# A two-block transformer on one core: weights laid out so that a partition's part of a load is one run

## The chip, the cores and the metric

The kernel runs on 1 core of one Trainium2 chip. The metric is device time in microseconds (us) of one execution; lower is better. The core has five engines that run side by side: TensorE (PE in the profile, with its weight loads as PEld), VectorE (DVE), ScalarE (ACT), GpSimd (POOL) and SyncE (SP). SP computes nothing here: it only issues loads. GpSimd issues some as well. The loads are carried out by 16 DMA engines.

## What is computed

256 tokens of width 1024, all in float32, go through two blocks, one after the other.

```python
def reference(...):
    x = first_block(x, p, positions, w_in, ..., w_branch_a, w_branch_b, w_out, w_ple, w_ple_gate, ln_g, ln_b)
    return second_block(x, c_2, positions_2, w_mod_2, b_mod_2, ..., w_sh_down_2, g_final_2)

def first_block(...):
        h = x @ w_in[i]                                   # 1024 x 9216
        ua, va, za, qh, kh, vh, zb, ga, gb = jnp.split(h, IN_OFFSETS, axis=-1)
        ya = ua * sa.reshape(bn, s_len, A_WIDTH) * jax.nn.silu(za)       # spatial gating
        o = diff_attention(q, k, vh.reshape(bn, s_len, B_HEADS, B_V_DIM), lam)
        merged = jax.nn.sigmoid(ga) * (ya @ w_branch_a[i]) + jax.nn.sigmoid(gb) * (yb @ w_branch_b[i])
        mix_out = merged @ w_out[i]
        ple = jax.nn.sigmoid(x @ w_ple_gate[i]) * (p[i] @ w_ple[i])
        x = layer_norm(DEEPNORM_ALPHA * x + mix_out + ple, ln_g[i], ln_b[i])

def second_block(...):
        mod = cond @ w_mod[l] + b_mod[l]                  # 1024 x 6144, cond = silu(c)
        shift_m, scale_m, gate_m, shift_f, scale_f, gate_f = ...
        h = rms_norm_2(x, g_mix_norm[l]) * (1.0 + scale_m) + shift_m
        x = x + gate_m * hybrid_mixer(h, ...)             # two attentions, w_in 1024 x 4008
        h = rms_norm_2(x, g_ffn_norm[l]) * (1.0 + scale_f) + shift_f
        x = x + gate_f * moe_ffn(h, ...)                  # 64 experts, 6 for each token, one shared expert
    return rms_norm_2(x, g_final)
```

An expert is `(silu(x @ gate) * (x @ up)) @ down` with gate and up of 1024 x 256 and down of 256 x 1024, so 1 MB each and 192 MB in all. The dense weights are about 75 MB, the modulation weights 25 MB.

## The kernel before

The program is written engine by engine; each engine's list is in a fixed order, and semaphores tie the lists together. Nothing is reordered when it runs.

**Dense half.** The dense weights come in the order of one list of names (`q0 q1 k0 ... wp0 wp1`). A load of this list takes 512 columns of a matrix and 512 of its 1024 rows: 1 MB into one of five slots of `ring`, as 128 partitions by 4 row blocks by 512 columns. The function `kn` makes the view: partition p gets the rows p, 128 + p, 256 + p and 384 + p of the half, so that its part of the load is four runs of 2 KB, each a full matrix row away from the next. A load is cut into two pieces. For each piece ScalarE makes a rounded copy (`hl`), VectorE the rest (`rlo`), and TensorE multiplies both by the activations, for two halves of the tokens (12 matmuls of 512 columns for a piece). A slot is free for the next load when TensorE has finished with it; SP waits for that (`freed`). The first two loads are cut in halves, between which the quarters of the input `xT` are loaded.

**Modulation.** Beside this, GpSimd makes `cond @ w_mod`, 12 blocks of 512 columns (the order is `in_turn`). A block comes in four quarters of 512 KB, two of them in flight in `mring`, each issued by GpSimd itself (`quarter`). With a quarter GpSimd does two multiplications (`mring`, for the first of a block `macc`) and as many additions into `macc`. TensorE then sums a finished block over the partitions, at places that `MOD_SUM` names; with the sixth and seventh block of the turn GpSimd must wait until TensorE has taken what lay in `macc`.

**Experts.** SP brings the expert weights in 1 MB loads into 19 slots of `slots_all`, in the order gate, gate, up, up of one pair of experts, then down, down of the pair before (`loads2`). Gate and up are viewed by `pk`: partition p gets rows 8p to 8p + 7, which are one run of 8 KB. Down is viewed by `kn`: two runs of 4 KB for each partition. A load waits until the slot's tenant of 19 loads before has been used (`emptied`). The down weights of the last two experts are loaded in two column halves of 512 KB, the last four loads of all. TensorE takes the experts in pairs: 64 gate and up matmuls of a pair (`slots_all,xe`), 16 of the down projection of the pair before (`slots_all,hh`, for the last pair `slots_all,hb`), the sum over the experts (`yy,ppt`), and in every fourth pair the gathering of tokens for the next four (`pp,h3hl`). The first expert loads are issued during the dense half, as soon as a place in memory is free.

Three small loads use views with short runs: the router's and a part of the shared expert's gate weights (`shared`, into one expert slot), the rest of the shared expert's gate and up weights (`shb`), and the latent columns `c0` (416 and 8 columns of one matrix).

Of the kernel before, what the change touches and what calls it, by code (L numbers as in the profile page):

```python
# [72 lines left out]
def kn(w, a, b):  # L73
    return w[:, a:b].rearrange("(k p) n -> p k n", p=128)


def two_blocks(nc, D, out):
    ctx = ExitStack()
    with ctx:
# [158 lines left out]
        SECOND = {"fq": 416, "fk": 928, "fv": 1440, "g0": 1960, "g1": 2472, "g2": 2984, "g3": 3496}  # L238
# [19 lines left out]
        def add_weights(name, W, a, k0, width=512):  # L258
            i = load("weights", (slice(0, 4 * width), 4, kn(W, a, a + width)[:, k0:k0 + 4]))
            add_pieces(name, i, width, 4, lambda s: s[:, 0:4 * width].rearrange("p (k n) -> p k n", k=4))  # L260

        for name in ("q0 q1 k0 k1 aln v0 v1 za0 za1 ua0 ua1 va0 va1 zb0 zb1 gb0 gb1 ga0 ga1 "
                     "pg0 pg1 ple ba0 ba1 bb0 bb1 ln wo0 wo1 c0 fq fk up fv g0 g1 g2 g3 of0 of1 "
                     "om0 om1 wp0 wp1").split():
            kind, c = name.rstrip("0123456789"), name[-1]
            if kind in FIRST:
                for k0 in (0, 4):
                    add_weights(name, WI, 512 * (FIRST[kind] + int(c)), k0)
            elif name in SECOND:
                for k0 in (0, 4):  # L270
                    add_weights(name, W2, SECOND[name], k0)
            elif kind in ("om", "of"):
                add_weights(name, D[WIDE[kind]], 512 * int(c), 0)
            elif kind in WIDE:
                for k0 in (0, 4):
                    add_weights(name, D[WIDE[kind]], 512 * int(c), k0)
            elif name in ("aln", "ln", "up"):
                beside[len(loads)] = name
            elif name == "ple":
                beside[len(loads)] = "pT"  # L280
                i = load("weights", (slice(0, 2048), 2, kn(D["w_ple"], 0, 1024)))
                for c in range(2):
                    add_pieces(f"ple{c}", i, 512, 2,
                               lambda s, c=c: s.rearrange("p (k n) -> p k n", k=2)[:, :, 512 * c:512 * c + 512])
            elif name == "c0":
                for k0 in (0, 4):
# [61 lines left out]
        WR, WSG, WSU = (pk(D[q], 8) for q in ("w_router_2", "w_sh_gate_2", "w_sh_up_2"))  # L348
        load2("shared", 8, WSG[:, :, 0:192])
        def downs(E):  # L350
            for q in range(2):
                load2(("d", E + q), 2, kn(D["w_exp_down_2"][E + q], 0, 1024))

        for E in range(0, 64, 2):
            for w, q in (("g", 0), ("g", 1), ("u", 0), ("u", 1)):
                load2((w, E + q), 8, pk(D["w_exp_gate_2" if w == "g" else "w_exp_up_2"][E + q], 8))
            if E == 2 * NS_AT:
                load2("sd", 2, kn(D["w_sh_down_2"], 0, 1024))
# [35 lines left out]
        shared_in, shb_in, sc_set = sem("shared_in"), sem("shb_in"), sem("sc_set")  # L394
# [246 lines left out]
        def ov_sync(e):  # L641
            e.dma_start(ht3[:, :, :], kept_h).then_inc(h_in, 16)
            with e.Fori(0, 64) as i:
# [6 lines left out]
                            .rearrange("e (k p) n -> p (e k) n", p=128)).then_inc(ov_w, 16)  # L650
# [73 lines left out]
        def _(e):  # L724
# [59 lines left out]
            def load_expert(i):  # L784
# [6 lines left out]
                if name == "shared":  # L791
                    dst = slot2("shared").rearrange("p (a b) -> p a b", a=8)
                    e.dma_start(dst[:, :, 0:64], WR).then_inc(shared_in, 16)
                    dst = dst[:, :, 64:256]
                e.dma_start(dst, src).then_inc(slot2_sem[i % NE], 16)

            for i, (kind, parts) in enumerate(loads):
# [12 lines left out]
                for cols_, rows, src in parts:  # L810
                    dst = slot(i)[:, cols_]
                    if rows > 0:
                        dst = dst.rearrange("p (a b) -> p a b", a=rows)
                    elif rows < 0:
                        dst = slot(i)[:, 0:4 * 424].rearrange("p (k n) -> p k n", k=4)[:, :, cols_]
                    e.dma_start(dst, src).then_inc(slot_sem[i % NS], 16)
# [5 lines left out]
            e.dma_start(shb[:, :, 0:64], WSG[:, :, 192:256]).then_inc(shb_in, 16)  # L822
            e.dma_start(shb[:, :, 64:320], WSU).then_inc(shb_in, 16)
# [12 lines left out]
            for q in range(2):  # L836
                e.dma_start(slot2(("d", 62 + q)).rearrange("p (a b) -> p a b", a=2)[:, :, 512:1024],
                            kn(D["w_exp_down_2"][62 + q], 512, 1024)).then_inc(last_half[q], 16)
# [15 lines left out]
        def _(e):  # L854
# [76 lines left out]
        def _(e):  # L931
# [286 lines left out]
            def route(b, m, ks):  # L1218
                w.wait_ge(*here2("shared"))
                w.wait_ge(shared_in, 16)  # L1220
# [8 lines left out]
            def shared_rest(b, m, ks):  # L1229
                w.wait_ge(shb_in, 32)  # L1230
# [1564 lines left out]
```

## Time and profile before

| | |
|---|---|
| timed runs | 1032.46, 1035.40, 1035.47 us (median 1035.4) |
| span of the profiled execution | 1030.8 us, 14720 instructions; its own time is not listed |
| what lies around the span | 1.7 to 4.7 us by the timed runs, 4.6 by the median |
| granted TensorE clock, mean over the span | 0.997 of 2.4 GHz |
| TensorE busy | 1004.6 us (97%) |
| VectorE, ScalarE, GpSimd busy | 554.8, 397.5, 386.5 us |
| DMA | 322.33 MB, mean 313 GB/s |
| SP's queue (q1) | 84592 packets, 291.95 MB |
| GpSimd's queue (q0) | 7840 packets, 28.90 MB |

The span goes from the first to the last instruction. "Busy" of TensorE is the time in which a matmul is under way by the profile's model, so a busy TensorE is not one at its peak; idle time is what a row shows as "idle before", with the engine that ended it. A transfer's "us to landing" goes from its issue until its data is complete.

### The profile page before, as it was taken

The numbers are of one execution on the slowest core, as the hardware profiler recorded it, in microseconds if no ns is written. First come the engines' busy times: TensorE is split into PE (matmuls) and PEld (weight loads), VectorE is DVE, ScalarE is ACT, GpSimd is POOL, SyncE is SP. The second block draws the span as 40 slices with busy tenths as digits, with TensorE's granted clock in tenths as the row PEclk, the third lists the DMA queues.
The fourth block names the chain that finished last, engine by engine and source line by source line (L and its number), as shares of the span: only waits on it lengthen the run. The fifth ranks groups of instructions, "written<-read, shape, count | busy, mean of one in ns | idle before, by whom it ended". The sixth has DMA issues, their size and how long they took to land. (4 is left out here: it accounts for less than half of the span.)

```text
span 1030.8 us, 14720 instructions
## 1 busy us (share of the span) xinstructions
PE 1004.6 (97%) x5970; PEld 728.5 (71%) x5970; DVE 554.8 (54%) x1006; ACT 397.5 (39%) x679; POOL 386.5 (37%) x311
## 2 busy tenths in 40 slices
PE   8999999999998899999999999999999999999997
PEld 7878888888887787888787565566656565566653
DVE  5899668867967896766666231222322221222353
ACT  5645777656434754567334121111211121111213
POOL 1399999997983099696000000000000000000000
PEclk9999999999999999999999999999999999999998
DMA  9967676667765396666787899999999999999994
GB/s 320 327 219 238 225 240 206 199 233 256 264 226 189 130 320 213 204 210 209 303 287 308 344 419 415 414 417 416 416 414 417 415 415 416 415 416 416 415 416 185
DMA packets 92789, 322.33 MB, mean 313 GB/s; under 512 B 8848, under 2 KB 11952, under 8 KB 75952
## 3 DMA queue, kind: packets, MB, share of 16 engines
q1 hardware_dynamic: 84592, 291.95, 74.1%
q0 software_dynamic: 7840, 28.90, 8.6%
q8 instruction: 48, 0.79, 0.3%
q10 hardware_dynamic: 288, 0.52, 0.1%
q14 instruction: 21, 0.17, 0.0%
HBM read 319.25 MB, written 2.10 MB: 312 GB/s over the span
## 5 line engine op out<-in xcount | busy, mean ns | idle before, releaser
L935 PE MATMUL ps<-hl,L 128*128 128x512 f32 (+1 forms) x1216 | 330.2, 393 | 7.2 <-DVE L L1841 3.9
L935 PEld LDWEIGHTS ps<-hl,L 128*128 128x128 f32 x1216 | 225.1, 188 | 57.1 <-issue 7.6
L1841 DVE TENSOR_TENSOR rlo<-ring,hl 128x1024 fp32r<-128x1024 f32 (+1 forms) x154 | 221.5, 1458 | 72.0 <-ACT hl L1412 71.4
L935 PE MATMUL ps<-slots_all,xe 128*64 128x256 f32 x2048 | 228.8, 381 | 0.5 <-DVE rt L2649 0.5
L1412 ACT ACTIVATE hl<-ring 128x1024 fp32r<-128x1024 f32 (+1 forms) x154 | 160.3, 1054 | 112.2 <-PE ps L935 102.9
L935 PEld LDWEIGHTS ps<-slots_all,xe 128*64 128x64 f32 x2048 | 144.3, 137 | 75.6 <-issue 5.3
L935 PE MATMUL ps<-rlo,L 128*128 128x512 f32 (+1 forms) x608 | 187.3, 389 | 1.0 <-DVE rlo L1841 0.9
L924 POOL CAST two<-ident 64x128 fp32r<-64x128 f32 x64 | 19.0, 297 | 430.0 <-PE ps L935 428.5
L871 POOL TENSOR_SCALAR mring<-mring,st 128x512 f32<-128x512 f32 x84 | 172.3, 2051 | 2.6 <-DMA mring<-in_w_mod 1.1
L935 PEld LDWEIGHTS ps<-rlo,L 128*128 128x128 f32 x608 | 113.8, 188 | 26.0 <-DVE rlo L1841 2.5
L873 POOL TENSOR_TENSOR macc<-macc,mring 128x512 f32<-128x512 f32 x84 | 125.8, 1498 | 7.0
L935 PE MATMUL ps<-slots_all,hh 128*64 128x512 f32 x496 | 113.3, 594 | 0.4 <-DMA slots_all<-in_w_exp_down 0.4
L1847 DVE SCALAR_TENSOR_TENSOR hh<-ps,gslot,hh 128x256 f32<-128x256 f32 x32 | 15.5, 484 | 181.6 <-ACT hh L1412 181.5
L1412 ACT ACTIVATE hh<-ps 128x256 f32<-128x256 f32 x63 | 24.3, 386 | 197.7 <-PE ps L935 195.9
L1412 ACT ACTIVATE yy<-ps 128x512 fp32r<-128x512 f32 x56 | 31.3, 596 | 152.1 <-PE ps L1312 114.7
L935 PEld LDWEIGHTS ps<-slots_all,hh 128*64 128x64 f32 x496 | 34.9, 137 | 61.1 <-issue 52.8
L1844 DVE TENSOR_SCALAR ppt<-ps,cols 128x128 fp32r<-128x128 f32 x64 | 19.5, 347 | 86.8 <-PE ps L935 86.8
L1841 DVE TENSOR_TENSOR yy<-ps,yy 128x512 fp32r<-128x512 f32 x56 | 36.8, 688 | 48.8 <-ACT yy L1412 48.8
L1312 PE MATMUL ps<-yy,ppt 128*128 128x512 f32 x248 | 63.0, 396 | 0.0
L1312 PEld LDWEIGHTS ps<-yy,ppt 128*128 128x128 f32 x248 | 46.0, 188 | 12.1 <-issue 3.1
L892 POOL DMA_DIRECT2D mring<-in_w_mod x48 | 36.9, 768 | 41.7 <-PE ps L935 26.4
L1412 ACT ACT_TABLE_LOAD x37 | 47.5, 1283 | 6.6 <-PE ps L935 5.2
(240 smaller groups left out, 863.9 us busy)
## 6 DMA issues: line engine op xcount, KB each, us to landing
slots_all<-in_w_exp_gate SPq DMA_DIRECT2D x64, 1024.0 KB, 22.3
slots_all<-in_w_exp_up SPq DMA_DIRECT2D x64, 1024.0 KB, 21.9
slots_all<-in_w_exp_down SPq DMA_DIRECT2D x62, 1024.0 KB, 22.8
ring<-in_w_in SPq DMA_DIRECT2D x48, 1024.0 KB, 5.9
mring<-in_w_mod POOLq DMA_DIRECT2D x48, 512.0 KB, 4.7
ring<-in_w_out SPq DMA_DIRECT2D x8, 1024.0 KB, 6.2
ring<-in_w_ple_gate SPq DMA_DIRECT2D x4, 1024.0 KB, 5.3
ring<-in_w_branch_a SPq DMA_DIRECT2D x4, 1024.0 KB, 5.8
```

The source lines that it names most:

```text
L871: e.tensor_scalar(v, v, s, None, ALU.mult).then_inc(mac, 1)
L873: e.tensor_tensor(acc, acc, v, ALU.add).then_inc(mac, 1)
L892: e.dma_start(mring[:, n % 2, :].rearrange("p (a b) -> p a b", a=2), kn(D["w_mod"], 512 * c, 512 * c + 512)[:, 2 * q:2 * q + 2]).then_inc( ...
L924: x = e.tensor_copy(two[s, i % 2, :].rearrange("p (e c) -> p e c", e=2), spread(ident[s, 64 * r + 2 * i:64 * r + 2 * i + 2], 64))
L935: return e.matmul(o, l, r, start=start, stop=stop)
L1312: return e.matmul(PS[n][:, :], l, r, start=start, stop=stop, skip_group_check=not opened)
L1412: return e.activation(o, i, f, **kw)
L1841: return e.tensor_tensor(o, a, b, op)
L1844: return e.tensor_scalar(o, a, s1, s2, op0, op1) if op1 is not None else e.tensor_scalar(o, a, s1, None, op0)
L1847: return e.scalar_tensor_tensor(out=o, in0=a, scalar=s, in1=b, op0=op0, op1=op1)
```

## The change

The host prepares the weights in another order before the kernel starts (`wide` for dense and modulation weights, `deep` for down weights), and the kernel loads them in that order. For a dense load a partition's four rows of 512 columns now lie one behind the other: one run of 8 KB instead of four of 2 KB. The same holds for modulation quarters (one of 4 KB instead of two of 2 KB), down weights (one of 8 KB instead of two of 4 KB), and the weights of router and shared expert, which are joined into two matrices, `w_route_2` and `w_shared_2`, loaded by one DMA each. The latent columns get a matrix of their own, `w_lat_2`, and one DMA for each half instead of two. Places in memory, semaphores of the slots, order of the loads and every computing instruction stay. The semaphore `shared_in` falls away. The work on the host is not part of the measured time.

```diff
-        def add_weights(name, W, a, k0, width=512):
-            i = load("weights", (slice(0, 4 * width), 4, kn(W, a, a + width)[:, k0:k0 + 4]))
+        def add_weights(name, src, width=512):
+            i = load("weights", (slice(0, 4 * width), 4, src))
...
             if kind in FIRST:
-                for k0 in (0, 4):
-                    add_weights(name, WI, 512 * (FIRST[kind] + int(c)), k0)
+                for h in range(2):
+                    add_weights(name, WI[FIRST[kind] + int(c), h])
...
             elif name == "c0":
-                for k0 in (0, 4):
-                    i = load("weights", (slice(0, 416), -4, kn(W2, 0, 416)[:, k0:k0 + 4]),
-                             (slice(416, 424), -4, kn(W2, 1952, 1960)[:, k0:k0 + 4]))
-                    add_pieces("c0", i, 424, 4, lambda s: s[:, 0:4 * 424].rearrange("p (k n) -> p k n", k=4))
+                for h in range(2):
+                    add_weights("c0", D["w_lat_2"][h], 424)
...
-        load2("shared", 8, WSG[:, :, 0:192])
+        load2("shared", 8, D["w_route_2"])
         def downs(E):
             for q in range(2):
-                load2(("d", E + q), 2, kn(D["w_exp_down_2"][E + q], 0, 1024))
+                load2(("d", E + q), 2, D["w_exp_down_2"][E + q])
...
-            load2(("d", 62 + q), 2, kn(D["w_exp_down_2"][62 + q], 0, 512))
+            load2(("d", 62 + q), 2, D["w_exp_down_2"][62 + q][:, :, 0:512])
...
-            e.dma_start(shb[:, :, 0:64], WSG[:, :, 192:256]).then_inc(shb_in, 16)
-            e.dma_start(shb[:, :, 64:320], WSU).then_inc(shb_in, 16)
+            e.dma_start(shb[:, :, :], D["w_shared_2"]).then_inc(shb_in, 16)
...
                 e.dma_start(mring[:, n % 2, :].rearrange("p (a b) -> p a b", a=2),
-                            kn(D["w_mod"], 512 * c, 512 * c + 512)[:, 2 * q:2 * q + 2]).then_inc(mod_in[n % 2], 16)
+                            D["w_mod"][c, q]).then_inc(mod_in[n % 2], 16)
...
+    def wide(W, starts, n=512):
+
+        return np.stack([W[:, a:a + n].reshape(-1, 4, 128, n).transpose(0, 2, 1, 3) for a in starts])
+
+    def deep(W):
+
+        return W.reshape(W.shape[:-2] + (2, 128, 1024)).swapaxes(-3, -2)
...
+        "w_in": wide(I["w_in"][0], range(0, 9216, 512)),
+        "w_lat_2": wide(np.concatenate([w2[:, 0:416], w2[:, 1952:1960]], 1), (0,), 424)[0],
...
+        "w_mod": wm.reshape(4, 2, 128, 12, 512).transpose(3, 0, 2, 1, 4),
...
+        "w_route_2": np.concatenate([I["w_router_2"][0], sg[:, 0:192]], 1).reshape(128, 8, 256),
+        "w_shared_2": np.concatenate([sg[:, 192:256], I["w_sh_up_2"][0]], 1).reshape(128, 8, 320),
...
+        "w_exp_down_2": deep(I["w_exp_down_2"][0]), "w_sh_down_2": deep(I["w_sh_down_2"][0]),
```

On SP, where the dense half ends and the expert loads begin, the list before reads as follows (`slots_all` are the expert slots, `ring` the dense ring, `shb` the shared expert's weights; the sizes are partitions by runs by elements, and one number where a partition's part is one run):

```order
L816 DMA ring<-in_w_out 128x4x512
L795 DMA slots_all<-in_w_exp_up 128x2048
L795 DMA slots_all<-in_w_exp_down 128x2x1024
L822 DMA shb<-in_w_sh_gate 128x8x64
L823 DMA shb<-in_w_sh_up 128x8x256
L795 DMA slots_all<-in_w_exp_down 128x2x1024
L795 DMA slots_all<-in_w_exp_gate 128x2048 x2
L795 DMA slots_all<-in_w_exp_up 128x2048 x2
L795 DMA slots_all<-in_w_exp_down 128x2x1024 x2
```

The same place of the changed list:

```order
L805 DMA ring<-in_w_out 128x2048
L788 DMA slots_all<-in_w_exp_up 128x2048
L788 DMA slots_all<-in_w_exp_down 128x2048
L811 DMA shb<-in_w_shared 128x2560
L788 DMA slots_all<-in_w_exp_down 128x2048
L788 DMA slots_all<-in_w_exp_gate 128x2048 x2
L788 DMA slots_all<-in_w_exp_up 128x2048 x2
L788 DMA slots_all<-in_w_exp_down 128x2048 x2
```

No load has changed its place; a down load now has the form of a gate or up load, and the two loads of `shb` are one.

On GpSimd, where the modulation begins, the list before (`mring` holds two quarters of modulation weights, `macc` the sums):

```order
L892 DMA mring<-in_w_mod 128x2x512 x2
L869 ISA
L869 TENSOR_SCALAR macc<-mring,st 128x512
L871 TENSOR_SCALAR mring<-mring,st 128x512
L873 TENSOR_TENSOR macc<-macc,mring 128x512
L892 DMA mring<-in_w_mod 128x2x512
```

And the changed one:

```order
L880 DMA mring<-in_w_mod 128x1024 x2
L857 ISA
L857 TENSOR_SCALAR macc<-mring,st 128x512
L859 TENSOR_SCALAR mring<-mring,st 128x512
L861 TENSOR_TENSOR macc<-macc,mring 128x512
L880 DMA mring<-in_w_mod 128x1024
```

Here too only the form of the load is another.

## Rows read from the trace of the kernel before

**Rows 1.** The page's slices: busy tenths in 40 equal slices of the span.
```profile
PE   8999999999998899999999999999999999999997
DMA  9967676667765396666787899999999999999994
```

**Rows 2.** Timeline of PE, 617 to 690 us: start, us, engine, line, operation, [idle before].
```profile
617.46 7.13 PE L935 MATMUL ps<-slots_all,xe 128*64 128x256 f32 x64
...
665.73 3.65 PE L935 MATMUL ps<-slots_all,hh 128*64 128x512 f32 x16
...
673.56 7.13 PE L935 MATMUL ps<-slots_all,xe 128*64 128x256 f32 x64
```

**Rows 3.** Windows, gate and up loads alone, then down loads: last column GB/s.
```profile
626.00:632.00 6.00, 6.00 (x36) 3.38 (x34) 2.03 (x6) 1.36 (x3) 0.58 (x2) 1.00 1.01 421
657.00:663.50 6.50, 6.50 (x63) 4.07 (x59) 1.26 (x2) 0.70 (x2) 0.00 (x0) 1.00 1.00 413
672.00:678.50 6.50, 6.50 (x61) 4.74 (x61) 1.65 (x3) 1.58 (x3) 0.00 (x0) 1.00 1.02 423
636.00:638.50 2.50, 2.50 (x22) 1.31 (x20) 0.47 (x1) 0.39 (x1) 0.00 (x0) 1.00 1.03 413
666.60:668.90 2.30, 2.30 (x14) 0.72 (x10) 0.87 (x3) 0.60 (x1) 0.00 (x0) 1.00 1.03 404
```

**Rows 4.** Timeline of PE, 985 us to the end.
```profile
994.40 1.02 PE L935 MATMUL ps<-slots_all,hh 128*64 128x512 f32 x2
995.86 3.65 PE L935 MATMUL ps<-slots_all,hh 128*64 128x512 f32 x14 [0.43 <-DMA slots_all<-in_w_exp_down]
...
1001.93 7.60 PE L935 MATMUL ps<-slots_all,xe 128*64 128x256 f32 x64
...
1015.21 4.26 PE L935 MATMUL ps<-slots_all,hb 128*64 128x512 f32 x16
```

**Rows 5.** DMA issues of 95 to 240 us: count, KB each, median us to landing.
```profile
ring<-in_w_in SPq DMA_DIRECT2D x17, 1024.0 KB, 5.2
mring<-in_w_mod POOLq DMA_DIRECT2D x18, 512.0 KB, 4.3
```

**Rows 6.** DMA issues of 527 to 540 us, where few loads are under way.
```profile
slots_all<-in_w_exp_gate SPq DMA_DIRECT2D x2, 1024.0 KB, 4.9
```

**Rows 7.** Timeline of PE, 0 to 16 us: the first two blocks.
```profile
7.47 1.21 PE L935 MATMUL ps<-hl,L 128*128 128x512 f32 x4 [0.95 <-ACT hl L1412]
...
11.43 1.21 PE L935 MATMUL ps<-hl,L 128*128 128x512 f32 x4 [0.60 <-ACT hl L1412]
```

**Rows 8.** Timeline, 240 to 252 us: GpSimd, and TensorE's sum of modulation.
```profile
244.65 0.78 POOL L892 DMA_DIRECT2D mring<-in_w_mod  x1 [0.30 <-POOL macc L873]
245.42 0.57 POOL L883 DMA_DIRECT2D rbuf<-in_x  x1
...
248.67 1.84 PE L935 MATMUL ps<-ones,macc 128*128 128x1 f32 x16
250.69 1.58 POOL L869 TENSOR_SCALAR macc<-mring,st 128x512 f32<-128x512 f32 x1 [4.70 <-PE ps L935]
```

**Rows 9.** Timeline, 300 to 322 us: VectorE beside GpSimd, and TensorE's waits.
```profile
300.76 1.23 DVE L1841 TENSOR_TENSOR rlo<-ring,hl 128x1024 fp32r<-128x1024 f32 x1 [2.45 <-ACT hl L1412]
...
315.22 1.16 PE L935 MATMUL ps<-hl,L 128*128 128x512 f32 x4 [1.15 <-ACT hl L1412]
315.59 3.45 DVE L1841 TENSOR_TENSOR rlo<-ring,hl 128x1024 fp32r<-128x1024 f32 x2
315.99 1.97 POOL L873 TENSOR_TENSOR macc<-macc,mring 128x512 f32<-128x512 f32 x1
...
320.42 0.66 PE L939 MATMUL ps<-ident,bs 128*128 128x128 f32 x4 [1.76 <-DVE bs L1841]
```

**Rows 10.** Groups by line: GpSimd's multiplications and additions, count, busy us, mean ns.
```profile
L871 POOL TENSOR_SCALAR mring<-mring,st 128x512 f32<-128x512 f32 x84 | 172.3, 2051 | 2.6 <-DMA mring<-in_w_mod 1.1
L873 POOL TENSOR_TENSOR macc<-macc,mring 128x512 f32<-128x512 f32 x84 | 125.8, 1498 | 7.0
```

More of the change, by code:

```diff
@@ L266, in two_blocks @@
             if kind in FIRST:
-                for k0 in (0, 4):
-                    add_weights(name, WI, 512 * (FIRST[kind] + int(c)), k0)
+                for h in range(2):
+                    add_weights(name, WI[FIRST[kind] + int(c), h])
             elif name in SECOND:
-                for k0 in (0, 4):
-                    add_weights(name, W2, SECOND[name], k0)
+                for h in range(2):
+                    add_weights(name, W2[SECOND[name], h])
             elif kind in ("om", "of"):
-                add_weights(name, D[WIDE[kind]], 512 * int(c), 0)
+                add_weights(name, D[WIDE[kind]][int(c), 0])
             elif kind in WIDE:
-                for k0 in (0, 4):
-                    add_weights(name, D[WIDE[kind]], 512 * int(c), k0)
+                for h in range(2):
+                    add_weights(name, D[WIDE[kind]][int(c), h])
             elif name in ("aln", "ln", "up"):
@@ L280, in two_blocks @@
                 beside[len(loads)] = "pT"
-                i = load("weights", (slice(0, 2048), 2, kn(D["w_ple"], 0, 1024)))
+                i = load("weights", (slice(0, 2048), 2, D["w_ple"]))
                 for c in range(2):
@@ L285, in two_blocks @@
             elif name == "c0":
-                for k0 in (0, 4):
-                    i = load("weights", (slice(0, 416), -4, kn(W2, 0, 416)[:, k0:k0 + 4]),
-                             (slice(416, 424), -4, kn(W2, 1952, 1960)[:, k0:k0 + 4]))
-                    add_pieces("c0", i, 424, 4, lambda s: s[:, 0:4 * 424].rearrange("p (k n) -> p k n", k=4))
+                for h in range(2):
+                    add_weights("c0", D["w_lat_2"][h], 424)
         slot_sem = [sem(f"slot{j}") for j in range(NS)]
@@ L357, in two_blocks @@
             if E == 2 * NS_AT:
-                load2("sd", 2, kn(D["w_sh_down_2"], 0, 1024))
+                load2("sd", 2, D["w_sh_down_2"])
             if E:
@@ L649, in ov_sync @@
                 e.dma_start(wdk_, D["w_exp_down_2"][bass.ds(i, 1)]
-                            .rearrange("e (k p) n -> p (e k) n", p=128)).then_inc(ov_w, 16)
+                            .rearrange("e p k n -> p (e k) n")).then_inc(ov_w, 16)
             e.wait_ge(ov_pe, 4 * 64 + 1)
@@ L790, in load_expert @@
                     dst = slot2(name).rearrange("p (a b) -> p a b", a=2)[:, :, 0:512]
[L791 to L794, printed above, removed]
                 e.dma_start(dst, src).then_inc(slot2_sem[i % NE], 16)
@@ L810, in _ @@
                 for cols_, rows, src in parts:
[L811 to L815, printed above, removed]
+                    dst = slot(i)[:, cols_].rearrange("p (a b) -> p a b", a=rows)
                     e.dma_start(dst, src).then_inc(slot_sem[i % NS], 16)
@@ L1229, in shared_rest @@
             def shared_rest(b, m, ks):
-                w.wait_ge(shb_in, 32)
+                w.wait_ge(shb_in, 16)
                 for k in ks:
@@ L2757 @@
                           (10000.0 ** (-np.arange(16, dtype=np.float64) / 16))]).astype(f)
+    w2 = I["w_in_2"][0]
+    wm = np.concatenate([wm[:, :3072], wm[:, 3072:5120].reshape(1024, 2, 128, 8).transpose(0, 1, 3, 2).reshape(1024, 2048),
+                         wm[:, 5120:]], 1)
+    sg = I["w_sh_gate_2"][0]
     gq, gkv = I["g_q_lat_2"][0], I["g_kv_lat_2"][0]
```

22 lines of the change are left out of this document (9 added, 13 removed).

## The prediction, made before the changed kernel was run

> **What bounds the kernel now.** I read the slices of the span first, then the expert stage alone, then its end, and last the places in the dense half where TensorE stands idle. The slices [rows 1] show two halves. Over the first 19 slices (490 us) TensorE is at 80% or more, mostly in the nineties, while the DMA engines, after the first two slices, sit mostly at 60 to 70%. From about 600 us both are full. So a faster transfer can pay only where a load is late, and the question is where that is.
>
> In the expert stage TensorE sets the pace at first. Four pairs of experts take 673.56 - 617.46 = 56.10 us, without a gap [rows 2]. In the same time 24 loads of 1 MB must pass. At 420 GB/s a load is 1,048,576 / 420e9 = 2.50 us, so 24 are 59.9 us. The DMA loses about 4 us on TensorE in every four pairs, and lives on what was loaded ahead while the dense half ran. At the end this is used up [rows 4]: the down projection that took 3.65 us [rows 2] starts at 994.40, does 2 of its 16 matmuls, and does the other 14 from 995.86 on, the wait named being for a down load. It ends at 999.51, so it took 5.11: 1.46 us lost. The gate and up matmuls of the last pair take 7.60 instead of 7.13 (0.47 lost), and the last down 4.26 instead of 3.65 (0.61 lost). Together 2.54 us. No other matmul of the stage waits for its weights. **2.54 us is thus all that faster expert loads can give back.**
>
> In the dense half a ring load lands 5.2 us after its issue and a modulation quarter 4.3 [rows 5]. One half block (12 matmuls, half a load) takes TensorE about 2.7 us, so a load lasts 5.4, and five ring slots stand ready. Late loads show only at the very start: TensorE's first two blocks wait 0.95 and 0.60 us for ScalarE, which waited for the load [rows 7].
>
> **The change, part by part.** It moves no instruction on any engine except that SP issues four DMAs fewer and TensorE has one wait fewer. What changes is the length of a run: 2 KB to 8 KB for dense loads, 4 KB to 8 KB for down loads, 2 KB to 4 KB for modulation quarters. The down weights of the last two experts, loaded in column halves, stay at 2 KB.
>
> *Down loads.* Gate and up loads already have the new form, so the price is in the trace. In three stretches of the saturated stage (chosen by the sizes of the packets in the trace) where only gate and up loads move, the DMA makes 421, 413 and 423 GB/s; in two where only down loads move, 413 and 404 [rows 3]. The worst of the one equals the best of the other, so nothing is the lower bound (rival B). The widest pair, 404 and 423, is 2.60 - 2.48 = 0.12 us a load. I take the means, 408.5 and 419: 2.567 - 2.503 = 0.064. Between the start of saturation and the first late load lie 56 down loads, and 58 before the last halves: 3.6 and 3.7 us (0 to 7). That is more than the 1.46 us lost at the first and than the 2.54 lost in all. From 0.044 us a load on, the late loads come in time and TensorE bounds the stage to its end: **-2.5 us** (0 to -2.5). More is not to be had from these loads, whatever their rate.
>
> The Trainium skill ("DMA: Bandwidth & Descriptors", section "Why small descriptors are slow (HBM only)") gives a packet a fixed overhead of about 3 cycles, which at the 850 MHz of the same page is 3.5 ns. An estimate from it: 8 packets fewer per engine and load are 0.028 us, 58 loads 1.6 us, and the sum below would be 1033.4. The rows show a difference of the same sign, about twice as large.
>
> *Dense loads.* A load that goes alone lands in 5.2 us [rows 5] with short runs and in 4.9 with 8 KB runs [rows 6]. The 0.3 us are hidden by the ring, except at the start: the two waits there shrink by at most 0.3 in all. Activations and constants pass there too, so I take **-0.1** (0 to -0.3). If the cover were gone, some 75 loads would be worth 0.3 us each; TensorE's back-to-back blocks say that it isn't. The shared, router and latent loads go into fewer, longer runs as well; they land long before use, and nothing behind them on SP was held up.
>
> *Modulation.* A quarter's issue keeps GpSimd for 0.78 us; a load with one run per partition, right behind it, for 0.57 [rows 8]. 48 issues at 0.2 are 9.6 us of GpSimd's time. Most of it buys idle time: at 250.69 GpSimd waits 4.70 us for TensorE anyway [rows 8], and no TensorE wait names GpSimd. After that restart seven issues come before 311 us, so GpSimd is 7 x 0.2 = 1.4 us ahead when it meets VectorE there. Two low-part subtractions of VectorE, 1.23 us each when GpSimd is quiet, take 3.45 beside it, and TensorE then waits 1.76 us [rows 9]. With GpSimd's last sum over 1.4 us earlier, between 0 and 3.45 - 2 x 1.23 = 0.99 us of this comes back. Other collisions move too, in either direction, so I take **-0.3** (0 to -1.0).
>
> Sum: 2.5 + 0.1 + 0.3 = 2.9. The profiled span of 1030.8 becomes 1027.9. Its own time is not listed beside it; the timed runs lie 1.7 to 4.7 us above the span, the median 4.6. **1035.4 - 2.9 = 1032.5 us.** Its own range is 1031.6 (2.5 + 0.3 + 1.0) to 1033.4 (a tail that gives 2.0, and nothing else).
>
> **The rivals.**
>
> *B, nothing moves.* The engines carry a byte at the same speed whatever the run; then the tail stays and the time is 1035.4. For it: the stretches overlap at 413 [rows 3], and the DMA engines are as full with one kind as with the other. Against it: the means differ, and loads that go alone differ too [rows 5, 6].
>
> *C, the dense half gains as well.* Both waits at 315.22 and 320.42 hang on collisions of VectorE and GpSimd [rows 9]. If the new phase removes both, 1.15 + 1.76 go: 1035.4 - 2.5 - 0.1 - 2.9 = 1029.9. For it: GpSimd has 1.4 us less to do before. Against it: the activations that VectorE and ScalarE must produce there have a chain of their own, which no load touches.
>
> *D, slower: the modulation stream starves.* Modulation quarters share the 16 DMA engines with ring loads. If the engines alternate between the queues packet by packet, each of a quarter's 8 packets per engine waits for 8 KB instead of 2 KB: 8 x 6144 B / 26.25 GB/s (a sixteenth of 420) = 1.9 us, so a quarter lands in 6.2 us instead of 4.3. GpSimd works on the quarter before for 2 x (2.05 + 1.50) = 7.1 us [rows 10], so that still fits. Beyond 7.1 every us is paid in each of 24 quarters before the sum that TensorE takes at 248.67, where GpSimd ended at 244.35, only 4.3 us ahead [rows 8]. With 24 x 0.2 = 4.8 us saved in issues, it decides from a mean landing of 7.1 + 9.1 / 24 = 7.5 us; at 8.0 the dense half is 12 us longer: 1032.5 + 12 = 1044.5. Against it: 0.9 us of reserve at the expected landing.
>
> The Trainium skill (same page, "Queues, rings and completion order") says that each DMA engine takes turns between queues at packet granularity, which is the mechanism of D. No row here shows the order of packets within an engine.
>
> **How the numbers follow.** Forecast 0.61, B 0.13, C 0.19, D 0.07. About 0.3%, 3.1 us, can be told from no change, so "faster" begins at 1032.3, inside the forecast's own range: I put 0.38 of the forecast there, and nearly all of C: 0.23 + 0.18 = 0.41. "Slower" is D, 0.07. The rest is 0.52. The range for 8 in 10 goes from 1030.2 (most of C) to 1035.6 (nearly all of B).
>
> **What would show it.** Right: no wait of TensorE for an expert load after 990 us, the down projection there at 3.65 and the last gate and up at 7.13; 420 GB/s in stretches of down loads; ring loads landing in about 4.9; 0.57 us for a modulation issue. Wrong: TensorE still waiting for down loads at the end (B), a gain before 560 us of more than 1.5 us (C), or GpSimd waiting again and again for quarters and TensorE for GpSimd near 250 us (D).

## The result, and the profile after

The changed kernel takes 1029.0 us (1027.44, 1027.85, 1030.15, 1030.29) where the kernel before takes 1035.4 on the same chip; the ratio is 0.9949 [0.9932, 0.9966], so 5.3 us less (3.5 to 7.0). The forecast was 2.9 less, 1032.5, with 1030.2 as its lower end. Two later jobs (each a set of runs on one chip) gave 0.9953 [0.9937, 0.9970] and 0.9939 [0.9920, 0.9958].

Time is span plus 1.7 to 1.9 us in every execution (1030.29 for a span of 1028.5, 1027.85 for 1026.1). What parts the executions of one kernel is mostly TensorE's granted clock, whose mean is listed with each: of twelve executions of one kernel below, the four with a mean of 0.998 or 0.999 took 1029.4 to 1030.2 us, the four with 0.995 1031.6 to 1032.4, and the four with 0.993 1033.1 to 1033.4. It is not all: the changed kernel took 1026.28 and 1029.74 us with the same mean of 0.999. So besides the medians I give medians "at full clock", over the executions with a mean of 0.998 or more. Over the jobs with several executions that is 1032.13 us for the kernel before (17 of 78) and 1027.06 for the changed one (8 of 20): 5.1 less. With 0.997 let in it is 1032.14 (23) and 1027.85 (11), 4.3 less, so these medians are good to about 1 us. (The mean also counts a fall of the clock in the last 2 to 5 us, which every profile has.)

The page of the changed kernel (span 1028.5), slices, answering to [rows 1]:

```profile
PE   8999999999999899999999999999999999999997
DMA  9857666667675386565878899999999999999994
GB/s 332 309 202 256 225 201 236 206 216 285 228 256 194 126 301 221 201 229 187 307 287 334 314 419 420 418 420 418 420 418 420 418 419 420 419 420 419 418 418 179
```

In the expert stage the DMA moves 418 to 420 GB/s; the page of before had 414 to 417 there. In the trace, down loads land 2.49 us after the load before them, as gate and up loads do; before it was 2.54. The timeline of TensorE at the end, answering to [rows 4]:

```profile
995.15 3.60 PE L923 MATMUL ps<-slots_all,hh 128*64 128x512 f32 x16
...
1001.18 7.13 PE L923 MATMUL ps<-slots_all,xe 128*64 128x256 f32 x64
...
1013.98 3.60 PE L923 MATMUL ps<-slots_all,hb 128*64 128x512 f32 x16
```

No late load is left: 3.60 for 5.11, 7.13 for 7.60, 3.60 for 4.26, together 2.6 us.

The rest lies in the dense half. Its timeline, answering to [rows 9] and [rows 8]: TensorE near 316 and 322 us, then VectorE, ScalarE and GpSimd there, and GpSimd's restart after the sum near 252 us.

```profile
312.84 1.03 PE L927 MATMUL ps<-ident,bs 128*128 128x128 f32 x8
...
316.77 1.17 PE L923 MATMUL ps<-hl,L 128*128 128x512 f32 x4 [0.16 <-DVE L L1828]
...
321.91 0.66 PE L927 MATMUL ps<-ident,bs 128*128 128x128 f32 x4 [1.71 <-DVE bs L1828]
```

```profile
313.26 2.76 DVE L1828 TENSOR_TENSOR rlo<-ring,hl 128x1024 fp32r<-128x1024 f32 x2
315.95 1.27 DVE L1828 TENSOR_TENSOR L<-ps,L 128x512 fp32r<-128x512 f32 x2
317.14 1.21 DVE L1828 TENSOR_TENSOR rlo<-ring,hl 128x1024 fp32r<-128x1024 f32 x1
...
319.30 1.23 DVE L1828 TENSOR_TENSOR rlo<-ring,hl 128x1024 fp32r<-128x1024 f32 x1 [0.95 <-ACT hl L1399]
```

```profile
318.21 2.01 ACT L1399 ACTIVATE hl<-ring 128x1024 fp32r<-128x1024 f32 x2 [2.71 <-DMA ring<-in_w_out]
```

```profile
253.97 2.77 POOL L857 TENSOR_SCALAR macc<-mring,st 128x512 f32<-128x512 f32 x1 [10.31 <-PE ps L923]
...
312.76 3.06 POOL L859 TENSOR_SCALAR mring<-mring,st 128x512 f32<-128x512 f32 x1
```

And four rows of the kernel before (TensorE, VectorE, then GpSimd) that the reading rests on:

```profile
310.29 1.03 PE L939 MATMUL ps<-ident,bs 128*128 128x128 f32 x8
```

```profile
311.01 3.46 DVE L1841 TENSOR_TENSOR rlo<-ring,hl 128x1024 fp32r<-128x1024 f32 x2
```

```profile
301.63 1.79 POOL L871 TENSOR_SCALAR mring<-mring,st 128x512 f32<-128x512 f32 x1 [1.06 <-DMA mring<-in_w_mod]
...
313.36 2.54 POOL L871 TENSOR_SCALAR mring<-mring,st 128x512 f32<-128x512 f32 x1
```

The wait of 1.15 us at the first place is 0.16. Its row of before names ScalarE, but the row after shows what ends last: the activations `L` that VectorE makes behind a pair of `rlo`. That pair takes 2.76 us; before it took 3.46, beside GpSimd. GpSimd's idle time near 252 us grew from 4.70 to 10.31: it is 5.6 us further ahead.

The second place is another matter. VectorE's pair of 3.45 us at 315.59 is gone, its two subtractions take 1.21 and 1.23 us, and TensorE still waits 1.71 us. Now a load is late: ScalarE stands idle for 2.71 us until a ring load of `w_out` lands (7.9 us after its issue at 310.30), VectorE waits for ScalarE, TensorE for VectorE. In the two other profiles of the changed kernel ScalarE waits 1.91 and 2.45 us for this load, and TensorE 0.93 and 1.48.

The start, answering to [rows 7], and the loads alone, answering to [rows 5]:

```profile
6.96 1.21 PE L923 MATMUL ps<-hl,L 128*128 128x512 f32 x4
...
11.73 1.20 PE L923 MATMUL ps<-hl,L 128*128 128x512 f32 x4 [1.40 <-ACT hl L1399]
```

```profile
ring<-in_w_in SPq DMA_DIRECT2D x17, 1024.0 KB, 4.9
mring<-in_w_mod POOLq DMA_DIRECT2D x18, 512.0 KB, 4.0
```

The first block starts earlier, the second later. Modulation issues take 603 ns on average (768 before). In this profile TensorE comes to the expert stage no sooner: it starts the experts at 575.46 us, before it was 574.77. The start, a wait at 54 us (2.08 for 0.88) and the fall of the clock behind it (last section) took what the other waits gave. In the two later profiles it is 573.95 and 573.21.

### The profile page after: what moved, and what is told of

Same layout as the page of the kernel before. It is cut to its first block and busy times, and to the rows that moved or that the text cites. A ratio compares the mean times of both kernels' runs of the same rounds, so it can differ in the third digit from the quotient of the medians.

```text
span 1028.5 us, 14716 instructions
## 1 busy us (share of the span) xinstructions
PE 1004.4 (98%) x5970; PEld 729.6 (71%) x5970; DVE 554.4 (54%) x1006; ACT 397.2 (39%) x679; POOL 378.0 (37%) x311
## 5 line engine op out<-in xcount | busy, mean ns | idle before, releaser
L857 POOL TENSOR_SCALAR macc<-mring,st 128x512 f32<-128x512 f32 x12 | 24.4, 2032 | 70.0 <-PE ps L923 62.9
```

Of the source, the lines that this page charges most:

```text
L857: e.tensor_scalar(acc, v, s, None, ALU.mult).then_inc(mac, 1)
```

## The experiments

**The parts alone and in pairs.** Each is the kernel before with some of the weights in the new form. The down weights alone:

```diff
-                load2(("d", E + q), 2, kn(D["w_exp_down_2"][E + q], 0, 1024))
+                load2(("d", E + q), 2, D["w_exp_down_2"][E + q])
```

> The kernel before, with the down weights of the experts alone in the new form. Theory 1 (the tail): only the last 30 us of the program change. No wait of TensorE for an expert load after 990 us, the down projection there 3.65 us instead of 5.11, the last gate and up matmuls 7.13 instead of 7.60, the last down below 3.7; the time is 2.5 us below the kernel before (2.2 to 2.7), and the dense half starts its expert stage within 0.3 us of the kernel before when TensorE's clock is granted alike. Rival (the layout of the down loads is not what sped them up, ring loads ahead were): waits at the end as before, gain below 0.5 us.

The modulation weights alone:

```diff
-                            kn(D["w_mod"], 512 * c, 512 * c + 512)[:, 2 * q:2 * q + 2]).then_inc(mod_in[n % 2], 16)
+                            D["w_mod"][c, q]).then_inc(mod_in[n % 2], 16)
```

> The kernel before, with the modulation weights alone in the new form. Theory 1 (the dense half gains by GpSimd): issues of 0.60 us instead of 0.77 put GpSimd ahead, TensorE's waits at 267, 315 and 425 us shrink by some 2.3 us in all as they did in the changed kernel; the expert stage starts 2 to 2.5 us earlier and the end keeps its late loads, so 2 to 2.5 us below the kernel before, or a little less where the late loads at the end take it back: the DMA has no more time than before from the start of saturation on, so TensorE's earlier arrival can be lost again, down to 0. Rival (longer runs of the ring loads make the gain of the dense half): no change of more than 0.5 us before 560 us.

Everything but these two (ring, latent, router and shared weights), here called the dense part; its core is

```diff
-                for k0 in (0, 4):
-                    add_weights(name, WI, 512 * (FIRST[kind] + int(c)), k0)
+                for h in range(2):
+                    add_weights(name, WI[FIRST[kind] + int(c), h])
```

> The changed kernel with the modulation weights and the experts' down weights back in the old form: ring loads, latent, router and shared weights in the new form. Theory 1: within 0.4 us of the kernel before, apart from where VectorE and GpSimd happen to meet; the waits at 267, 315 and 425 us stay. Rival (the ring loads make the gain of the dense half): 2 to 2.5 us earlier into the expert stage, with the modulation issues still at 0.77 us.

And the changed kernel itself:

> The changed kernel again. Theory (two levels in both kernels, 2.7 to 3 us apart, from whether TensorE's granted clock falls for some 3.4 us near 57 us): times near 1027.6 and near 1030.2, none between; a profile with the clock at 1.0 throughout has a span of about 1025.7, one with the fall about 1028.4. Rival (the spread is in what lies around the span): the clock falls in every execution, and span and time part by varying amounts.

Later, in one job, the down edit with the modulation edit, and the down edit with the dense part:

> The kernel before with down and modulation weights in the new form; ring, latent, router and shared weights stay old. Theory (the ring's long runs bring nothing, and hold up the start): as fast as the whole change or up to 2 us faster; input's second quarter at 6.8 to 7.7 us, TensorE's second block at 10.7 to 11.7, gaps at 315 and 425 us 0.55 and 1.43, no wait for expert loads at the end; 1026 to 1029. Rival (the ring's form matters in the dense half): slower than the whole change by over 1 us.

> The changed kernel with the modulation weights alone in the old form. Theory (the modulation's form makes the dense half's gain): gaps at 267, 315 and 425 us as in the kernel before (0.85, 1.5, 2.05), the end without late loads, second block at 11.7 to 13.8; 1032 to 1034.5, so most of the change's gain is gone. Rival: below 1031.

The waits in the table are those of TensorE in the timeline at the places that have 267, 315, 320 and 425 us in the kernel before. The gaps of the expectations are the same places counted from the start of the last matmul before, and so 0.3 to 0.4 us longer (0.55 for a wait of 0.16, 1.43 for 1.15). The rows of 267 and 425 us, of the kernel before and, for 425, of the changed one:

```profile
267.62 1.17 PE L935 MATMUL ps<-hl,L 128*128 128x512 f32 x4 [0.47 <-DVE bs L1841]
...
425.48 0.50 PE L935 MATMUL ps<-mnegr,identr 128*128 128x256 f32 x2 [1.80 <-DVE att L2048]
```

```profile
426.31 0.51 PE L923 MATMUL ps<-mnegr,identr 128*128 128x256 f32 x2 [1.15 <-DVE att L2035]
```

| in the new form | median us (n) | ratio to before | at full clock (n) | waits 267, 315, 320, 425 | sum |
|---|---|---|---|---|---|
| nothing | | | 1032.13 (17) | 0.47, 1.15, 1.76, 1.80 | 5.2 |
| down | 1031.99 (12) | 0.9980 [0.9966, 0.9993] | 1029.85 (4) | 0.44, 1.09, 1.77, 1.80 | 5.1 |
| modulation | 1033.58 (12) | 1.0001 [0.9984, 1.0018] | 1030.42 (2) | 0, 0.16, 2.00, 1.15 | 3.3 |
| dense | 1036.03 (12) | 1.0026 [1.0006, 1.0046] | none | 0.45, 1.10, 1.76, 1.75 | 5.1 |
| down, modulation | 1029.13 (12) | 0.9956 [0.9942, 0.9970] | 1028.32 (4) | 0, 0.17, 1.99, 1.16 | 3.3 |
| down, dense | 1032.42 (12) | 0.9983 [0.9970, 0.9997] | 1029.97 (4) | 0.46, 1.12, 1.77, 1.78 | 5.1 |
| all | 1029.12 (10) | 0.9953 [0.9937, 0.9970] | 1027.06 (8) | 0, 0.16, 0.93 to 1.71, 1.15 | 2.2 to 3.0 |

The kernel before took 1033.98 (33) beside the first three and the last, and 1034.47 (23) beside the two pairs. Four things follow.

*Down* gives 2.0 us by the medians, 2.3 at full clock, as expected. TensorE at the end of that kernel:

```profile
994.28 3.60 PE L935 MATMUL ps<-slots_all,hh 128*64 128x512 f32 x16
...
1000.30 7.13 PE L935 MATMUL ps<-slots_all,xe 128*64 128x256 f32 x64
...
1013.11 3.60 PE L935 MATMUL ps<-slots_all,hb 128*64 128x512 f32 x16
```

*Modulation* takes 1.8 us or more out of the four waits in all five profiles of the table's kernels that have it, and without it they keep 5.1. The wait at 54 us is not in the sum, and it grew: 0.88 before, 1.98 and 2.02 in the two profiles with new modulation and old dense weights, so some 1.1 us goes again there. On top of down the modulation is worth 1.5 us at full clock (1029.85 to 1028.32), on top of down and dense 2.9 (1029.97 to 1027.06); by the ratios it is 2.5, and 3.1 or 4.5. Alone it shows nothing in the median: its profiled execution gained the waits and lost more to the clock, which fell to 0.5 at 320 and 426 us (mean 0.993), and its twelve executions have a mean of 0.994 (before: 0.996). Besides, its expert loads are still late at the end (4.62, 7.60 and 4.34 us there), so that a TensorE that comes sooner would wait longer for them, as the expectation allowed. Which of the two it was I can't tell.

*Dense* gives nothing by itself: 0.1 us more on top of down at full clock, and alone it is slower by 0.06 to 0.46% (one of its twelve executions took 1046.04 us, with a mean clock of 0.987), which I had not expected. Both theories of its run fell: without new modulation the ring's form does not touch the four waits, and it costs at the start (below). Beside new modulation it may give something: 1.3 us at full clock (1028.32 to 1027.06), none by the ratios. There the wait at 320 us hangs on the late ring load, which landed after 8.2 us in both profiles with the old form and after 7.1 to 7.9 in the new one, and TensorE waited 2.00 and 1.99 against 0.93 to 1.71.

*Two levels* were too simple a view of the spread: the changed kernel's ten times lie from 1026.58 to 1032.75, with several between the levels I named, and its second profile had the fall of the clock near 15 us, not near 57.

**What in the modulation's form removes the waits.** Three things come with it: shorter issues, earlier landings, and so a GpSimd that is ahead. First the issues, given back as idle instructions on GpSimd that only write a scratch; from an issue to GpSimd's next instruction the changed kernel takes 0.65 us, the kernel before 0.81.

```diff
                             D["w_mod"][c, q]).then_inc(mod_in[n % 2], 16)
+                for j in range(2):
+                    e.memset(nap[:, (2 * n + j) % 8:(2 * n + j) % 8 + 1], 0.0)
```

> The changed kernel with two small MEMSETs (0.1 us each by the page of the changed kernel) on GpSimd behind each of the 48 modulation issues, in a scratch that nothing reads: GpSimd is as long at a quarter as before the change, the loads keep their long runs. Theory (the dense half gained because GpSimd's issues got shorter and its collisions with VectorE moved): the gap of TensorE at 315 us is 1.5 us again instead of 0.55, the one at 425 us 2.0 instead of 1.4; 1.5 to 2.4 us slower than the changed kernel in the same clock. Rival (the shorter landing of the modulation quarters did it): gaps as in the changed kernel, same time within 0.5 us.

Two MEMSETs brought it only to 0.71, so this was no test. Four bring it to 0.765, six to 0.82. Beside these, one single load in the old form (`w_mod_old` is the matrix as it was):

```diff
-                            D["w_mod"][c, q]).then_inc(mod_in[n % 2], 16)
+                            kn(D["w_mod_old"], 512 * c, 512 * c + 512)[:, 2 * q:2 * q + 2] if n == 30
+                            else D["w_mod"][c, q]).then_inc(mod_in[n % 2], 16)
```

> The changed kernel with four small MEMSETs behind each modulation issue. Two of them moved the next GpSimd instruction by only 0.06 us (issue to next instruction 0.71 us instead of 0.65, in the kernel before 0.81); four should give about 0.16 and so the kernel before's pace with the changed kernel's landings. Theory (issue time): the gap at 315 us is 1.5 us again and the one at 425 us 2.0. Rival (landing of one quarter): GpSimd never waits for a quarter between 254 and 320 us and the gap at 315 us stays 0.55.

> The changed kernel with a single modulation load, the one that the kernel before issued at 292.6 us, back in the old form. Theory (this load, which runs beside the loads of the two rows ln_g and ln_b, landed after 9.0 us instead of 6.2 and let GpSimd wait for 1.0 us, and that put it beside VectorE at 315 us): it lands after 8.5 to 9.5 us, GpSimd waits about 1 us for it, the gap at 315 us is 1.5 us again instead of 0.55; nothing else changes, about 1 us slower than the changed kernel in the same clock. Rival (issue time of all quarters together): gap 0.55, no change.

> The changed kernel with six small MEMSETs behind each modulation issue: from an issue to the next instruction 0.82 us, as in the kernel before (0.81); 0.65 in the changed kernel, 0.71 with two, 0.765 with four. Theory A (issue time alone): gap at 425 us 2.0 to 2.1 (1.43, 1.49 and 1.56 so far) and at 315 us 1.5. Theory B (issue time sets 425, but at 315 it is swallowed): 425 near 2.05, 315 at 0.55.

> The six MEMSETs and the one modulation load near 292 us in the old form. Theory B (it takes both at 315 us: the longer issues and the late landing): GpSimd waits about 1 us for that load, is 2.5 us later beside VectorE than in the changed kernel, gap at 315 us 1.5; at 425 us near 2.05. If the gap at 315 us stays 0.55, something else of the modulation's old form is needed there.

> The six MEMSETs and a start of the modulation 8 us later, all loads in the new form, so that GpSimd has the kernel before's pace and its small lead of some 5 us at the sum near 250 us, but no late landing. Theory B: gap at 267 us 0.8 (as in every run with a small lead), at 315 us 0.55, at 425 us near 2.05. Rival (lead and pace are enough): 315 at 1.5.

| changed kernel with | waits 267, 315, 320, 425 | sum | time |
|---|---|---|---|
| two MEMSETs | 0, 0.16, 0.97, 1.22 | 2.4 | 1030.60 (5) |
| four | 0, 0.17, 1.03, 1.29 | 2.5 | 1029.50 (4) |
| one old load | 0.40, 0.16, 2.04, 1.16 | 3.8 | 1030.63 (4) |
| six | 0, 0.51, 1.76, 3.02 | 5.3 | 1030.71 (1) |
| six, one old load | 0, 0.16, 0.66, 3.01 | 3.8 | 1032.44 (1) |
| six, late start | 0, 0.52, 1.78, 2.99 | 5.3 | 1034.92 (1) |

Each row has one profile; the last three kernels were executed once, beside 1031.87 us for the kernel before, so their times say little. Neither cause alone brings the wait at 315 us back: six MEMSETs bring 0.35 of 1.0 us. The one old load did what was asked of it, GpSimd waited for it:

```profile
301.18 1.56 POOL L859 TENSOR_SCALAR mring<-mring,st 128x512 f32<-128x512 f32 x1 [0.85 <-DMA mring<-in_w_mod_old]
```

but the wait stayed at 0.16. The run with both is no test of the two together: there the old load was issued at 296.99 us, 5 us behind the loads of `ln_g` and `ln_b`, it landed after 6.48 us, and GpSimd did not wait for it. What six MEMSETs bring back is the sum, 5.3 us as in the kernel before, at other places: most of it at 425, more than the 2.05 of both theories, and nothing at 267, not with the late start either, which had been expected. There VectorE and GpSimd stand like this (six MEMSETs, timeline of VectorE, then GpSimd, then TensorE):

```profile
418.93 1.23 DVE L1831 TENSOR_TENSOR rlo<-ring,hl 128x1024 fp32r<-128x1024 f32 x1
420.08 1.97 DVE L1831 TENSOR_TENSOR rt<-bs,cs 128x128 f32<-128x128 f32 x4
```

```profile
418.99 2.30 POOL L862 TENSOR_TENSOR macc<-macc,mring 128x512 f32<-128x512 f32 x1
```

```profile
424.99 0.51 PE L926 MATMUL ps<-mnegr,identr 128*128 128x256 f32 x2 [3.02 <-DVE att L2038]
```

GpSimd's addition starts just behind `rlo` and takes 2.30 us instead of 1.29: about the time that `rlo` has left comes on top. VectorE's four small operations start at 420.08 and take 1.97 instead of 0.89: the addition's end at 421.29 is 1.2 us away. In both rows the one that comes second takes longer by about what the other has left. The Trainium skill ("SBUF — State Buffer", section "Who interferes with whom") says that a VectorE instruction with two inputs in SBUF contends with a GpSimd instruction that reads SBUF, and that the ports which the two share are an exclusive lock. The rows agree, on both engines.

So the sum of the waits hangs on where GpSimd stands against VectorE, and not in proportion to GpSimd's pace: with 0.06 and 0.12 us more for a quarter it is 2.4 and 2.5, within the changed kernel's own 2.2 to 3.0, with 0.17 it is 5.3, 3.8 and 5.3. Not all of it is the meeting of the two engines: at 320 us ScalarE waits 0.87 to 3.01 us for the load of `w_out` in every profile with new modulation except two, those of six MEMSETs without the old load, where VectorE's pair takes 3.45 us and TensorE waits 1.76 and 1.78, as before. The MEMSETs write to SBUF themselves; what that alone does to VectorE no run shows. Open is which part of the modulation's old form put the waits of the kernel before at 267 and 315 us. For 267 there is a pattern: the wait is there in all seven profiles in which GpSimd idled 4.70 or 4.91 us before its restart near 252 us (the four with the old modulation, the one old load, and the two late starts below), and in none of those in which it idled 4.2 us (six MEMSETs) or over 10. In the seven, VectorE has five `rlo` to make in one go from about 258 us on (8.8 us), in the others four (5.7 to 6.6), and TensorE at 267 waits for what VectorE makes behind them.

**The start.** In the changed kernel the input's second quarter, issued at 1.7 us, lands later. The first two ring loads were put back into the old form:

```diff
+            if name == "q0":
+                for h in range(2):
+                    add_weights(name, kn(D["w_in_old"], 3072, 3584)[:, 4 * h:4 * h + 4])
-            if kind in FIRST:
+            elif kind in FIRST:
```

> The changed kernel, with the first two ring loads (the four halves between which the input's quarters are loaded) in the old form, 2 KB runs. Theory (long runs of the ring hold up the input's second quarter, whose runs stay at 2 KB): the second quarter lands at 6.8 to 7.7 us instead of 8.9 to 9.5, TensorE's second block starts at 10.7 to 11.4 us instead of 11.7 to 13.8, and its clock no longer falls behind that block; what comes back at the end is less, since a later start leaves VectorE more ahead at 54 us: 0 to 1.5 us faster than the changed kernel. Rival (the late start is only the spread from execution to execution): second block between 11.7 and 13.8 as before, no change.

> The changed kernel, for comparison on the same chip: second block of TensorE between 11.7 and 13.8 us, gap at 315 us 0.55, at 425 us 1.43; 1027 to 1030.5 us.

> The changed kernel with the first two ring loads in the old form, again, beside the changed kernel on the same chip. Theory (the long runs of the first loads cost some 2 us up to 55 us): input's second quarter at 7 to 7.7 us instead of 8.5 to 9.5, TensorE at the place of the 54 us gap 1.5 to 2.5 us earlier, median 1 to 2.5 us below the changed kernel. Rival: the difference between 1028.4 and 1029.1 in two jobs was the spread of the clock alone; median within 0.5 us.

DMA issues of 1.7 to 1.9 us, the last column from issue to landing, of the kernel before, the changed kernel in the first and in the last job, and the changed kernel with the old start:

```profile
bs<-in_xT SPq DMA_DIRECT2D x1, 256.0 KB, 6.0
```

```profile
bs<-in_xT SPq DMA_DIRECT2D x1, 256.0 KB, 7.8
```

```profile
bs<-in_xT SPq DMA_DIRECT2D x1, 256.0 KB, 8.4
```

```profile
bs<-in_xT SPq DMA_DIRECT2D x1, 256.0 KB, 5.1
```

The landing is as expected: 5.9 and 5.1 us after the issue in the two profiles with the old start, so at 7.7 and 6.8 us. One profile does not fit, that of six MEMSETs, which has the new start and landed it after 5.0. Less clear is the second block: it begins at 11.71 and 11.11 us with the old start, and at 11.73 to 13.84 in the five profiles of the changed kernel and of the dense part. The expected gain of 1 to 2.5 us did not come: side by side the medians are 1028.03 with the old start (0.9934 [0.9917, 0.9950]) and 1027.33 without it (0.9939 [0.9920, 0.9958]), no difference, and at full clock over all jobs 1026.15 (3) against 1027.06 (8). One reason stands in the profiles: at 54 us TensorE waits for `rlo` anyway when it comes early (0.93 and 0.95 us with the old start), and not at all when it comes late (two of the three profiles of the changed kernel), so about 1 us of the loss is given back there.

**GpSimd later.** At 54 us GpSimd computes beside VectorE too, so GpSimd's start was moved behind it, alone and with the old start:

```diff
-            w.wait_ge(pe_w, both(blocks["k0"][1]))
+            w.wait_ge(pe_w, both(blocks["k1"][0]))
```

> The changed kernel, with GpSimd's modulation starting about 8 us later (behind the first piece of the block after). Theory (TensorE's wait of 1.2 to 2.4 us at 54 us, and the fall of the clock behind it, come from GpSimd beside VectorE): GpSimd computes from about 53.5 us instead of 45.4, the gap at 54 us goes below 0.5 us, the rest of the dense half stays, since GpSimd waits for TensorE at 252 us anyway: 1 to 2.5 us faster than the changed kernel. Rival (GpSimd is then late for one of its sums before 250 us): TensorE waits for GpSimd near 160 us, slower by some us.

> Both edits: the first two ring loads in the old form and GpSimd's modulation 8 us later. Theory: the second block at 10.7 to 11.4 us and no gap above 0.5 us at 54, so that the earlier start is kept: 2 to 3.5 us faster than the changed kernel. Rival (VectorE alone, without GpSimd, sets the time at 54 us): the earlier start is lost at 54 again, and the time is that of the late modulation alone.

The wait at 54 us is gone in both profiles, and 0.38 us at 267 are back, where GpSimd idles 4.91 us near 252 us. For the cause of the wait at 54 only the second says something (0.93 and 0.95 with the old start, none with GpSimd later): in the first TensorE's second block began late, at 13.47 us, and there the changed kernel has no wait either. The expected gains of 1 to 3.5 us are not shown. The times are 1028.32 (6; 0.9930 [0.9914, 0.9946]) and 1028.07 (5; 0.9927 [0.9912, 0.9941]), with 1028.37 (5; 0.9928 [0.9913, 0.9943]) for the old start in that job. All three lie below the changed kernel's ratios by 0.1 to 0.3%, less than the intervals tell apart; a version that beats it is not shown.

## Why the prediction was wrong

**The tail: right.** 2.5 us were forecast, 2.0 to 2.3 measured for the down weights alone, and all three signs came: 3.60, 7.13, no wait. The size of 0.064 us a load, read from windows between 404 and 423 GB/s, was 0.05 by the landings; the threshold of 0.044 held. The Trainium skill's overhead ("DMA: Bandwidth & Descriptors", section "Why small descriptors are slow (HBM only)") had given an estimate of 0.028; the measurement is larger. Rival B is refuted.

**The start: wrong in sign.** "They shrink by at most 0.3" looked at the ring loads alone. The input's quarters, whose runs stay at 2 KB, go between them; the second lands 1.2 to 2.4 us later in the three profiles of the changed kernel, and how much of that reaches the end is less than the runs can tell.

**The modulation: the step that failed.** The term "I take -0.3 (0 to -1.0)" should have been -1.5 to -2.9 (at full clock). Its first half was right: issues shrank by 0.165 us, 603 for 768. Then it followed one collision, VectorE's pair at 315.59, with 1.4 us of advance and at most 0.99 to gain from the wait of 1.76 at 320.42. Three things were wrong with that.

The advance was 3.15 us: measured against TensorE's transposes (310.29 before, 312.84 after), the multiplication beside the second `rlo` moved from 3.07 us behind to 0.08 ahead. Issues gave 1.2 us since the restart; the late landing of one quarter (9.0 us, a wait of 1.06 at 301.63 that the trace of before showed) had gone as well; and the 15 multiplications between became shorter, 30.9 us for 33.2.

The place gave little. The collision at 315.59 is gone, and the wait behind it is 1.71, 0.93 and 1.48 us, since a ring load is late there. "The 0.3 us are hidden by the ring, except at the start" held in the trace of before, but not once GpSimd stood elsewhere.

The gain came from the places that "other collisions move too, in either direction" priced at nothing: 1.0 us at 315.22, 0.47 at 267 and 0.65 at 425; 54 us took up to 1.2 back.

Rival C came out near the measured time, 1029.9 for 1029.0, partly by luck. It was right that the dense half gains by the meetings of VectorE and GpSimd, and about its first place, where 1.0 of 1.15 us went. At its second, 320, the gain lies between -0.24 and 0.83 over the profiles with new modulation in the first table, and 267 and 425 made up for it. "A chain of their own, which no load touches" was wrong: a load of `w_out` sets that wait now. Its condition, a GpSimd 1.4 us ahead, is not what decides: the MEMSETs show no gain or loss in proportion. Rival D is refuted: GpSimd waits for no quarter between 254 and 320 us, and quarters land in 4.0 us.

**Span and median.** "1035.4 - 2.9" set the profile's gain against a median of other executions. The profiled one had an unbroken clock up to 1025.5 us and, with 1.7 to 1.9 us around every span, belongs to the time of 1032.46, not to 1035.4; 4.6 us "around the span" were seen in no execution. The forecast's difference is not touched by that, but some of the 6.4 us between the two medians of the first job may be how often the clock fell in so few executions.

## What to carry to other kernels

Where a change shortens an engine that is off the path but shares something with one that is on it, list every wait of the path that ends at the second engine, and give the sum of them as the bound; a single collision's price is too small, and phase decides the rest. Ask of each such wait what would end it next if the collision went: here a load that had been in time became late. Before subtracting from a median, check which of the timed executions the profile is, by span and granted clock. When long runs are given to one load, look at the short ones that land beside it.

## What the runs showed of the hardware

TensorE's granted clock fell after some pauses and not after others of the same length. In the changed kernel's first profile TensorE paused 2.08 us at 54 us; windows of TensorE (first), then the other engines, granted clock, DMA share and GB/s:

```profile
54.00:56.00 2.00, 0.45 (x2) 0.03 (x1) 1.97 (x2) 1.13 (x2) 2.00 (x2) 1.00 0.71 190
56.00:58.00 2.00, 1.47 (x5) 1.18 (x6) 2.00 (x3) 0.00 (x0) 2.00 (x1) 0.80 0.98 393
58.00:60.00 2.00, 2.00 (x7) 1.52 (x6) 2.00 (x2) 0.14 (x1) 1.92 (x2) 0.50 0.08 33
60.00:62.00 2.00, 2.00 (x9) 1.65 (x8) 2.00 (x2) 0.92 (x1) 1.66 (x3) 0.85 0.06 6
```

The clock is at 0.5 of 2.4 GHz (1.2 GHz, its lower level) from 57.2 to 60.6 us, when TensorE is already at work again. Its timeline there:

```profile
56.53 0.73 PE L923 MATMUL ps<-rlo,L 128*128 128x512 f32 x2 [2.08 <-DVE rlo L1828]
57.10 1.81 PE L923 MATMUL ps<-hl,L 128*128 128x512 f32 x4
...
59.56 1.57 PE L923 MATMUL ps<-hl,L 128*128 128x512 f32 x4
...
61.44 1.08 PE L923 MATMUL ps<-hl,L 128*128 128x512 f32 x4
...
62.81 0.39 PE L923 MATMUL ps<-hl,L 128*128 128x512 f32 x1
```

A group of six matmuls takes 1.37 us at full clock (61.44 to 62.81); the two from 57.10 to 61.44 took 4.34 us instead of 2.74. The fall cost 1.6 us.

The same pause without a fall stands in the profile of down and modulation (2.02 us at 56.55), and a pause of 2.07 us near 345 us is followed by a fall in the old start's profile and by none in that of the changed kernel beside it. A change that only moves pauses may thus change how often the clock falls, and medians of few executions would carry that along; no run here shows it by itself.
